# Moving the second SiLU gate of a state-space group from the next group's first slot to the end of its own last slot

**Profile.** The page is one execution under the profiler, slowest core; times in us unless marked ns, Lnnn a source line. Parts: engine busy times, 40 slices in busy tenths (PEclk is TensorE's granted clock), DMA queues, the critical chain, the costliest instruction groups (busy, mean ns, idle before and its releaser), DMA issues.

```text
span 1929.7 us, 25872 instructions
## 1 busy us (share of the span) xinstructions
PE 1820.5 (94%) x8610; PEld 1498.8 (78%) x8610; DVE 1039.3 (54%) x1446; ACT 798.1 (41%) x1133; POOL 247.7 (13%) x316
## 2 busy tenths in 40 slices
PE   2899999999999999989999999889999989999997
PEld 1677777778888888868888888578888768888885
DVE  5667777774246666359545653545665443323333
ACT  2555666664122222255313523543442365314522
POOL 3101111110002110022111114111110110000001
PEclk9899999999999999899999989899999999999998
DMA  6333333334336563226455653011112222332331
GB/s 273 95 99 110 109 107 99 98 100 148 112 121 199 185 197 103 77 92 213 142 168 170 195 165 119 33 45 34 45 44 76 78 77 98 98 98 87 98 100 64
DMA packets 63009, 220.52 MB, mean 114 GB/s; under 512 B 8640, under 2 KB 8896, under 8 KB 61920
## 3 DMA queue, kind: packets, MB, share of 16 engines
q1 hardware_dynamic: 44112, 160.72, 25.3%
q0 software_dynamic: 17696, 56.70, 9.6%
q10 hardware_dynamic: 1136, 2.23, 0.3%
HBM read 217.39 MB, written 2.23 MB: 114 GB/s over the span
## 4 chain that ended last, share of the span: by engine, by line
PE 75%; DVE 11%; ACT 5%; DVEq 4%; issue 3%; ACTq 2%; DMA 1%; SPq 0%
PE bank L377 19%; PE bank L379 19%; PE bank L378 19%; PE bank L871 2%; PE bank L1005 2%; PE bank L1006 2%; PE bank L1007 2%; DVE xs L699 2%; PE bank L408 1%; PE bank L410 1%; PE bank L409 1%; DVE bc L699 1%; DVEq L720 1%; PE bank L1050 1%; PE bank L1051 1%
## 5 line engine op out<-in xcount | busy, mean ns | idle before, releaser
L352 ACT ACTIVATE whi<-wraw 128x1024 fp32r<-128x1024 f32 x280 | 295.9, 1058 | 509.7 <-PE bank L379 416.8
L363 DVE TENSOR_TENSOR wlo<-wraw,whi 128x1024 fp32r<-128x1024 f32 x280 | 347.9, 1243 | 287.1 <-ACT whi L352 271.5
L377 PE MATMUL bank<-uhi,whi 128*128 128x512 f32 x1236 | 490.4, 397 | 3.6 <-DVE wlo L363 3.6
L379 PE MATMUL bank<-uhi,wlo 128*128 128x512 f32 x1236 | 483.9, 392 | 0.0
L378 PE MATMUL bank<-ulo,whi 128*128 128x512 f32 x1236 | 483.8, 391 | 0.0
L377 PEld LDWEIGHTS bank<-uhi,whi 128*128 128x128 f32 x1236 | 233.9, 189 | 51.1 <-DVE wlo L363 3.8
L379 PEld LDWEIGHTS bank<-uhi,wlo 128*128 128x128 f32 x1236 | 233.6, 189 | 49.3
L378 PEld LDWEIGHTS bank<-ulo,whi 128*128 128x128 f32 x1236 | 234.1, 189 | 47.5 <-issue 0.2
L377 PE MATMUL bank<-vhi,whi 128*128 128x512 f32 x688 | 270.3, 393 | 0.0
L378 PE MATMUL bank<-vlo,whi 128*128 128x512 f32 x688 | 269.8, 392 | 0.0
L379 PE MATMUL bank<-vhi,wlo 128*128 128x512 f32 x688 | 269.7, 392 | 0.0
(11 more groups left out here) (319 smaller groups left out, 2340.0 us busy)
## 6 DMA issues: line engine op xcount, KB each, us to landing
wraw<-in_units SPq DMA_DIRECT2D x280, 512.0 KB, 3.5
aring<-in_ada POOLq DMA_DIRECT2D x160, 256.0 KB, 3.7
slab<-in_ada SPq DMA_DIRECT2D x8, 1024.0 KB, 17.9
es<-decay_rows POOLq DMA_DIRECT2D x32, 256.0 KB, 3.9
eac<-decay_rows POOLq DMA_DIRECT2D x32, 128.0 KB, 3.0
x<-in_xT SPq DMA_DIRECT2D x2, 1024.0 KB, 8.4
xr<-in_xT ACTq DMA_DIRECT2D x1, 2048.0 KB, 12.6
outT<-xr SPq DMA_DIRECT2D x8, 256.0 KB, 2.1
```

The source lines that it names most:

```text
L352: act.activation(whi[:, at % SLOTS, :], wraw[:, at % RAW, :], ACT.Copy).then_inc(w_hi, 1)
L363: dve.tensor_tensor(wlo[:, at % SLOTS, :], wraw[:, at % RAW, :], whi[:, at % SLOTS, :].bitcast(f32), ALU.subtract).then_inc(w_split, 1)
L377: pe.matmul(out, wh, rhs_hi(k), start=first and k == 0, stop=False)
L379: mm = pe.matmul(out, wl, rhs_hi(k), start=False, stop=last and k == KT - 1)
```

**Starting point.**

- median of 3 runs: 1931.71 us (1927.65 to 1934.26)
- profiled execution, its own time: 1931.71 us
- its span in the profile: 1929.7 us
- TensorE matmul busy: 1820.5 us, 94%
- VectorE busy: 1039.3 us, 54%
- ScalarE busy: 798.1 us, 41%
- GpSimd busy: 247.7 us, 13%

**Task.**

```python
def mixer_sublayer(u, w_in, ...):
    proj = u @ w_in
    gl, cb, cc, cx, z, xbc, dt = jnp.split(proj, split_at, axis=-1)
    ...
    xbc = jax.nn.silu(causal_depthwise_conv(xbc, ssm_conv_w) + ssm_conv_b)
    xs, bs, cs = jnp.split(xbc, ...)                # 32 heads of 64, 8 groups of state 128
    y = ssd_scan(xs * dt[..., None], dt * a, bs, cs)
    y = y + d_skip[:, None] * xs
    y = y * jax.nn.silu(z)                          # the gate
    y = y * lax.rsqrt(mean(y * y, per group) + EPS) * ssm_norm_w
    p_ssm = y @ w_ssm_out
    ...
```

**Patch.** The gate of slot 5 (`zs[:, 1]`) was taken from its bank in slot 0 of the next group, behind that group's first convolution eviction. It is now taken at the end of slot 5 of its own group, behind the last exponentials, and so ahead of the weight copy that opens the next group's slot 0. `act_gate` now also holds the waits for its unit and for `f_y`, which were at its calls.

```diff
--- before.py
+++ after.py
@@ -651,9 +651,11 @@
             act.drain()
             act.activation(es[:, c:c + 2], es[:, c:c + 2], ACT.Exp, scale=-1.0).then_inc(S["e_exp"], 1)
 
-        def act_gate(act, k, b):
-            act.activation(zs[:, k - 4, :], psum[b][:], ACT.Silu).then_inc(S["z_s"], 1)
-            act.drain().then_inc(bank_free[b], 1)
+        def act_gate(act, g, k, it, ph, ku):
+            wait_unit(act, ph, it, ku)
+            wait(act, S["f_y"], g)
+            act.activation(zs[:, k - 4, :], bank(ph, ku)[:], ACT.Silu).then_inc(S["z_s"], 1)
+            act.drain().then_inc(freed(ph, ku), 1)
 
         def act_slot(act, k, g, par_, prev, it, ph, ku, here):
 
@@ -661,13 +663,8 @@
                 act_silu(act, g, par_, k - 1)
             if here and k < 4:
                 act_conv(act, g, par_, k, it, ph, ku)
-            if prev and k == 0:
-                act.wait_ge(unit_done, 6 * g)
-                act_gate(act, 5, 1 if par_ else 3)
             if here and k == 4:
-                wait_unit(act, ph, it, ku)
-                wait(act, S["f_y"], g)
-                act_gate(act, 4, PH[ph]["banks"][ku])
+                act_gate(act, g, k, it, ph, ku)
             if k == 4 and prev:
                 act.wait_ge(S["f_y"], g)
                 act.activation(sqs[:], ys[:, 1 - par_, :, :], ACT.Square).then_inc(S["f_sq"], 1)
```

**Outcome.** The kernel now needs 0.91% more time.

| | before | after |
|---|---|---|
| median | 1930.9 us of 4 runs (1927.65 to 1934.26) | 1948.02 us of 4 runs (1947.31 to 1950.8) |
| ratio | | 1.0091, 95% interval 1.007 to 1.0111 |
| profiled execution, its own time | 1931.71 us | 1946.6 us |
| span in the profile | 1929.7 us | 1944.7 us |
| TensorE matmul busy | 1820.5 us | 1822.4 us |

The kernel became slower by 0.9%, and no engine had notably more work to do: the busy times differ by 1.9 us at most, the span by 15.0 us. The added time is idle time.

What follows compares the result with a forecast made beforehand. The prediction took the ScalarE-VectorE chain in the state-space stage as the bound: six crossings times 2.14 us is 12.8 us, and 1931.7 + 12.8 = 1944.5 us. It predicted 1944.0 us, between 1936.0 and 1949.0.

Steps and rivals of the forecast that it cites:

- What paces the stage: State-space stage: the chain between ScalarE and VectorE sets the pace; TensorE, busy 42.26 of 45 us, follows it.
- strongest objection: State-space stage: TensorE's own work sets the pace, its 2.7 us idle per 45 us absorbs the delay, leaving 1931.7 us.
- The old place was free, and leaving it gave nothing back: Behind the next group's first convolution eviction: load, SiLU and gap run during VectorE's three taps, cost nothing; leaving returns nothing.
- The price of one crossing: Ahead of the weight copy: load 1.28, SiLU 0.60 and gap 0.26 add 2.14 us at each of six crossings.
- The gap behind the gate: ScalarE's idle time behind the gate's SiLU, put at 0.26 us.
- The first crossing: First of eight crossings: ScalarE waits 4.47 us for TensorE, which swallows the gate, so no cost.
- The last crossing: Crossing into the gate stage, which has no taps: nothing counted.

**Why the prediction held, and where its sum was off.**

**Main cause.** The kernel is slower because the SiLU table load (1.28 us), the gate (0.60 us) and the idle time behind it (0.19 to 0.65 us) were put ahead of a weight copy on ScalarE that VectorE stands waiting for at the crossing from one group to the next. VectorE's wait there grew from 0.73 to 3.41 us, by 2.68 us, and the period of a group with it, from about 45 to 47.2 and 47.7 us, with busy times that changed by about 0.1 us. With the table load alone moved there the kernel took 1941.0 us, and with the gate alone, as a plain copy that needs no table, 1937.5 us, against 1931.9 us. At a crossing where ScalarE's loop returns, a group grew by 1.42 and 1.22 us in these two, which adds up to the 2.67 us of the whole change within 0.03 us.

**What paces the stage: right.** The prediction held that a chain of ScalarE and VectorE sets the period and TensorE, busy 42.3 of 45 us, only follows. Its own strongest objection was that TensorE's work sets the pace and its 2.7 us of idle time per group would take up the delay. Between the groups the delay came out whole: TensorE is still busy 42.4 us per group, and its idle time rose to 4.8 to 5.3 us.

**The old place was free, and leaving it gave nothing back: right.** The prediction held that the gate's old place, behind the first eviction of a group, lay beside three taps on VectorE and so cost nothing. After the change ScalarE waits 2.42 us there for these taps, in place of 0.37 us. With the gate moved up by only one place, ahead of the first eviction, the kernel took 1939.7 us: the hole in which the gate was free begins behind that eviction.

**The price of one crossing: a little too small.** The prediction added up a table load, a SiLU and a gap to 2.14 us for each of six crossings. They cost 2.22 to 2.31 us where ScalarE goes on within its program and 2.63 to 2.67 us at the two where its loop returns; 14.3 us together instead of 12.8, and none of the six took up a part of the delay. Two sizes were off. The gap behind the gate, put at 0.26 us, was 0.19 us within the loop's body and 0.30 us where the loop is left, but 0.60 to 0.65 us where it returns. And an overlap was lost that the sum did not have: before, the copy started 0.09 us before the exponentials' end, while the table load started 0.01 us behind that end.

**The price of a table load.** The load measures 1283 ns here, and with the load alone moved ahead of the weight copy a group grew by 1.42 us. The Trainium skill, "ScalarE: Activation LUTs", section "What ACT_TABLE_LOAD costs", states about 1283 ns for a load and about 1380 ns for a drain with it, 2.66 us per switch. The load agrees; the drain did not come on top of it in this chain, so the measurement decides for the smaller price. The overlap of some 93 ns between neighbouring activations that the same section of the Trainium skill states agrees with the 0.09 us above.

**The first crossing: right.** The prediction counted the step from the first group to the second as free, because ScalarE waits 4.47 us for TensorE in it anyway. That wait fell to 1.66 us, and the eviction behind it started at 117.38 instead of 117.20 us.

**The last crossing: missed.** The prediction counted nothing for the crossing into the stage that follows the eighth group, as there are no taps in it. The stretch around it grew by 1.2 us. VectorE's scan step also stands behind the weight copy in its program, and TensorE waits for that step:

```profile
PE bank L588 <- DVEq L744: 0.7, 1, 0.7
```

```profile
PE bank L588 <- DVEq L742: 1.8, 1, 1.8
```

These are TensorE's waits around that crossing (total us, times, longest), of the kernel before and of the kernel after; L588 is a matmul of the scan, L744 and L742 are the end of VectorE's scan step. They grew by 1.1 us. VectorE's wait for the copy grew there by 2.19 us (0.87 to 3.06 us), so about 1 us of the delay was taken up. The kernel with the load alone moved bears this out: its copy came 1.42 us later for VectorE, and the stretch grew by 0.43 us. With the gate alone moved the delay was 0.76 us, and the stretch did not grow (48.83 us against 49.07).

**The whole.** Forecast were 1944 us, 12 to 13 us more; measured were 1948.0 us, near the upper end of the stated range. The two profiles differ by 15.0 us in span: the six inner crossings make 14.3 us, the last one 1.2 us, and the stretches outside them together 0.5 us less. The medians differ by 17.1 us, with an interval of 1.007 to 1.0111 for the ratio, which is 13.5 to 21.4 us. The 2 us between profile and medians lie within that scatter and were not traced to any instruction.

**What to carry to other kernels.**

When work is moved along an engine's program, ask at the new place which engine stands waiting for the next instruction there, and at the old place what the engine did right behind: here ScalarE is 41% busy, and yet at the crossings between groups one place costs every microsecond while another, three activations later, costs none. A table switch that cannot be avoided is best put where the engine would wait anyway; here both places have the same number of loads and differ by 15 us. When the cost of a crossing is summed, count everything that stands behind the delayed instruction in the waiting engine's program, not only its largest part.

**What was not expected of the hardware.**

ScalarE's idle time between the gate and the next weight copy was 0.19 us within the body of its loop and 0.60 to 0.65 us where the loop returns, in the kernel after the change and in the one with the gate moved as a plain copy. Before the change, the copy started 0.97 us after the start of the exponentials, 0.09 us before their end, at both places: with a running activation at the body's end no gap shows at the return. None shows with the table load as the last instruction of the body either: at 209.69 us the copy started 0.01 us behind the load's end. The gap shows where the gate is followed by a drain and a semaphore update at the loop's end; which of them makes it was not taken apart.
